# The latents' value tiles move from the fourth head's end to between the attention's first blocks

**Profiler page.** One profiled execution on the slowest core, in us unless ns is written; L12 is line 12 of the kernel. 1 busy time (PEld: TensorE's weight loads), 2 busy tenths in 40 slices (PEclk: granted clock), 3 DMA queues, 4 the chain that ended last, 5 costly groups with the idle time before them and its releaser, 6 DMA issues.

```text
span 1295.3 us, 15336 instructions
## 1 busy us (share of the span) xinstructions
PE 1257.3 (97%) x5883; PEld 999.3 (77%) x5883; DVE 686.4 (53%) x968; ACT 556.9 (43%) x849; POOL 410.3 (32%) x313
## 2 busy tenths in 40 slices
PE   7999999999999999999999998999989999999998
PEld 5777887878888888888887865565768888888886
DVE  4977444352237311221396545476458758768636
ACT  5496325352222212221465434655456455453452
POOL 4434532545555544544564332211421000000000
PEclk8999999999999999999999999999989999999999
DMA  6423121323333333332342231100215451612431
GB/s 176 148 66 86 53 74 49 114 74 114 98 98 96 98 100 92 96 99 75 110 98 81 65 82 49 49 29 22 83 33 197 123 168 34 185 42 65 146 114 65
DMA packets 193776, 118.11 MB, mean 91 GB/s; under 512 B 22740, under 2 KB 182688, under 8 KB 193320
## 3 DMA queue, kind: packets, MB, share of 16 engines
q1 hardware_dynamic: 192600, 114.17, 30.6%
q10 hardware_dynamic: 976, 2.90, 0.6%
q0 software_dynamic: 128, 0.07, 0.0%
HBM read 112.65 MB, written 4.47 MB: 90 GB/s over the span
## 4 chain that ended last, share of the span: by engine, by line
PE 83%; DVE 9%; ACT 4%; issue 2%; DMA 1%; POOL 1%; SPq 0%; DVEq 0%; ACTq 0%
PE bank L2270 15%; PE bank L2271 15%; PE bank L2272 15%; PE bank L1331 3%; PE bank L1333 3%; PE bank L1332 3%; PE aux L1343 3%; PE aux L1345 3%; PE aux L1344 3%; PE bank L1227 1%; PE aux L1167 1%; DVE al L2971 1%; PE aux L1243 1%; ACT wh L2643 1%; DVE cc L1753 1%
## 5 line engine op out<-in xcount | busy, mean ns | idle before, releaser
L2223 POOL TENSOR_TENSOR wl<-raw,wh 128x512 fp32r<-128x512 f32 (+1 forms) x282 | 382.1, 1379 | 541.8 <-ACT wh L2643 541.8
L2643 ACT CAST wh<-raw 128x1024 fp32r<-128x1024 f32 (+1 forms) x177 | 183.2, 1039 | 292.5 <-PE bank L2272 237.4
L2270 PE MATMUL bank<-ah,wh 128*128 128x512 f32 x656 | 261.5, 399 | 0.5 <-DVE craw L3053 0.4
L2272 PE MATMUL bank<-al,wh 128*128 128x512 f32 x656 | 255.7, 390 | 0.0
L2271 PE MATMUL bank<-ah,wl 128*128 128x512 f32 x656 | 255.5, 389 | 0.0
L2270 PEld LDWEIGHTS bank<-ah,wh 128*128 128x128 f32 x656 | 123.2, 188 | 30.9 <-issue 6.0
L2272 PEld LDWEIGHTS bank<-al,wh 128*128 128x128 f32 x656 | 123.1, 188 | 26.0
L2271 PEld LDWEIGHTS bank<-ah,wl 128*128 128x128 f32 x656 | 123.3, 188 | 25.7 <-issue 1.2
L998 DVE TENSOR_TENSOR y<-bank,sg 128x512 f32<-128x512 f32 x22 | 15.2, 692 | 155.9 <-PE bank L2272 150.5
L2270 PE MATMUL bank<-yh,wh 128*128 128x512 f32 x240 | 93.5, 389 | 0.0
L2271 PE MATMUL bank<-yh,wl 128*128 128x512 f32 x240 | 93.4, 389 | 0.0
(11 more groups left out here) (468 smaller groups left out, 2226.9 us busy)
## 6 DMA issues: line engine op xcount, KB each, us to landing
raw<-in_w_up SPq DMA_DIRECT2D x54, 512.0 KB, 4.0
raw<-in_w_in SPq DMA_DIRECT2D x39, 512.0 KB, 3.8
raw<-in_w_down SPq DMA_DIRECT2D x24, 512.0 KB, 3.8
raw<-in_w_gate SPq DMA_DIRECT2D x22, 512.0 KB, 3.8
raw<-in_w_out SPq DMA_DIRECT2D x16, 512.0 KB, 3.7
quad_z<-in_w_down SPq DMA_DIRECT2D x12, 512.0 KB, 4.4
raw<-in_ple_gate SPq DMA_DIRECT2D x8, 512.0 KB, 3.9
raw<-in_w_down SPq DMA_DIRECT2D x8, 384.0 KB, 3.4
```

The costliest lines, as they stand in the source:

```text
L2223: nc.gpsimd.tensor_tensor(wl[pl.slot[b]][:, half], raw[b % RAW][:, half], wh[pl.slot[b]][:, half].bitcast(F32), ALU.subtract).then_inc(wl_ ...
L2270: nc.tensor.matmul(ps, h[:, c:c + P], mh[:, k, :], start=(n == 0), stop=False)
L2272: last = nc.tensor.matmul(ps, h[:, c:c + P], ml[:, k, :], start=False, stop=(n == nk - 1))
L2643: nc.scalar.copy(wh[pl.slot[b]][:, 0:w], raw_of(b)[:, 0:w]).then_inc(wh_ready, 1)
```

**Old kernel.**

| what | before |
|---|---|
| time, median of 3 runs | 1296.7 us (1296.7 to 1298.72) |
| profiled execution, its own time | 1297.12 us |
| its span in the profile | 1295.3 us |
| granted TensorE clock, mean | 0.991 |
| busy TensorE matmul (PE) | 1257.3 us, 97% |
| busy weight load (PEld) | 999.3 us, 77% |
| busy VectorE (DVE) | 686.4 us, 53% |
| busy ScalarE (ACT) | 556.9 us, 43% |
| busy GpSimd (POOL) | 410.3 us, 32% |
| weight casts on ScalarE (L2643), x177 | 183.2 us, mean 1.039 us |
| chain of work that ended last | PE 83%, DVE 9%, ACT 4% |

**Computes.**

```python
def token_mixer(a, cos, sin, w_in, ..., q_norm, w_uq, kv_norm, w_ukv, w_out):
    proj = a @ w_in
    ...
    h_ml = mlstm_chunkwise(q_ml, k_ml, v_ml, gates[..., :ML_HEADS], gates[..., ML_HEADS:])
    h_ml = rmsnorm(h_ml, ml_head_norm.reshape(ML_HEADS, ML_V))
    h_ml = h_ml * jax.nn.sigmoid(o_ml.astype(jnp.float32)).reshape(B, S, ML_HEADS, ML_V)
    ...
    q = (rmsnorm(c_q, q_norm) @ w_uq).reshape(B, S, MLA_HEADS, MLA_NOPE + MLA_ROPE)
    kv = (rmsnorm(c_kv, kv_norm) @ w_ukv).reshape(B, S, MLA_HEADS, MLA_NOPE + MLA_V)
    ...
    h_mla = causal_block_attention(q, k, kv[..., MLA_NOPE:]).astype(a.dtype)
    return jnp.concatenate([h_ml, h_mla], axis=-1) @ w_out
```

**Change tried.** The four value tiles leave the list of steps, and the attention's first three score blocks are issued after the fourth head's step 4, ahead of its step 5. Tile 0 is now computed after the list, ahead of block 0, tile 1 after block 0, and tiles 2 and 3 after block 1. They are written to the two banks that later take the attention's outputs (`pv`), so they wait for the head's denominators (tile 0), for its numerator to have been read (tile 1), and for the copy of the tile two before (2 and 3). VectorE copies two of them after block 0's share and two after block 1's, and it scales block 1 behind the head's last step. The quarters of the first output tile move from one after each of blocks 0 to 3 to two after block 2 and two after block 3. ScalarE goes through the tiles' entries, with the weight cast that hangs on them, after it has copied block 3.

```diff
--- before.py
+++ after.py
@@ -672,8 +672,6 @@
                     if fillers:
                         MIX2_STEPS.append(fillers.pop(0))
                 if (h, s) == (H - 1, 4):
-                    MIX2_STEPS.append(("uv2", 0, 0))
-                if (h, s) == (H - 1, 5):
                     MIX2_STEPS.append(("attention_start", 0, 0))
 
                 if len(fillers) <= 9:
@@ -1139,13 +1137,25 @@
 
                 if kind == "uq2":
                     gemm("uq2", j, mov=(cqh, cql), ready=(cq_ready, 0) if j == 0 else None)
-                elif kind == "uk2":
+                else:
                     pe.wait_ge(cq_ready, 3)
                     for i in range(4):
                         gemm("uk2", i, mov=(ckh, ckl))
+
+            def latent_values(c):
+
+                t, b = pe_tile(pe, "uv2", c), pl.tiles[pl.at["uv2", 0]][2]
+                if c == 0:
+                    pe.wait_ge(dn_ready, H)
+                elif c == 1:
+                    pe.wait_ge(hm_ready, H)
                 else:
-                    b = pl.tiles[pl.at["uv2", 0]][2]
-                    by_token("uv2", lambda c: c, ckh, ckl, [b], 1, T, T)
+                    evacuated(pe, "uv2", c - 2)
+                ps, s = pv[c % 2][:, :], slice(c * P, (c + 1) * P)
+                h, l = wh[pl.slot[b]][:, T:2 * T], wl[pl.slot[b]][:, T:2 * T]
+                nc.tensor.matmul(ps, ckh[:, 0, s], h, start=True, stop=False)
+                nc.tensor.matmul(ps, ckh[:, 0, s], l, start=False, stop=False)
+                nc.tensor.matmul(ps, ckl[:, 0, s], h, start=False, stop=True).then_inc(gemm_done, 1)
 
             def scores(h, j):
 
@@ -1218,8 +1228,6 @@
                     pe.wait_ge(kf_ready, MLA_H)
                     evacuated(pe, "uq2", MLA_H - 1)
                     pe.wait_ge(mask_ready, 1)
-                if i < 3:
-                    evacuated(pe, "uv2", (i - pl.at["uv2", 0]) % NBANK)
                 if i >= 3:
                     pe.wait_ge(prob_ready, i - 2)
                 n = (ib + 1) * P
@@ -1233,8 +1241,7 @@
                 if j == 0:
                     pe.wait_ge(pt_evac, 2 * NC * (t + 1))
                     if t == 0:
-
-                        pe.wait_ge(hm_ready, H)
+                        evacuated(pe, "uv2", NC - 1)
                     if t >= 2:
 
                         pe.wait_ge(al_ready, KD * F_MIX2 + 4 + t - 1)
@@ -1254,7 +1261,6 @@
                     pe.wait_ge(pt_evac, i - 1)
                 else:
                     pe.wait_ge(dn_ready, H)
-                    evacuated(pe, "uv2", NC - 1)
                 for j in range(ib + 1):
                     last = nc.tensor.transpose(tb[i % 2][:, j * P:(j + 1) * P], pm[:, i % 3, j * P:(j + 1) * P], ident)
                 last.then_inc(at_ps, 1)
@@ -1270,7 +1276,7 @@
                     gemm(i, s, part=(int(kind[4]), 3))
                 elif kind == "latent_norms":
                     latent_norms()
-                elif kind in ("uq2", "uk2", "uv2"):
+                elif kind in ("uq2", "uk2"):
                     latents(kind, i)
                 elif kind == "attention_start":
                     for n in range(3):
@@ -1283,9 +1289,12 @@
                     pe.wait_ge(ml_sum, H)
                 gemm("wouta", m, part=(k, 4), into=aux[0])
 
+            latent_values(0)
             for i in range(NI):
                 attention(i)
-                for k in ((), (0,), (1,), (2, 3))[i % NC] if i >= NC else (i,):
+                for c in ((1,), (2, 3))[i] if i < 2 else ():
+                    latent_values(c)
+                for k in ((), (0,), (1,), (2, 3))[i % NC] if i >= NC else ((), (), (0, 1), (2, 3))[i]:
                     first_half(i // NC, k)
             for j in range(NC):
                 att_values(MLA_H // 2 - 1, j)
@@ -1512,12 +1521,9 @@
                     act.wait_ge(kr_ready, 1)
                     nc.scalar.copy(kf[64:P, j, :], krr[64:P, :]).then_inc(kf_ready, 1)
                     tile("uq2", j)
-                elif kind == "uk2":
+                else:
                     for i in range(4):
                         keys(i)
-                else:
-                    for c in range(NC):
-                        tile("uv2", c)
 
             def mlstm(h, s):
                 if s == 0:
@@ -1602,6 +1608,9 @@
                     exps(2)
             for i in range(NI):
                 turned(i)
+                if i == 3:
+                    for c in range(NC):
+                        tile("uv2", c)
                 if i == 0:
                     upper(F_MIX2, H - 1, H - 1, h32[:, 0, :], (h32_ready, H32_BASE[F_MIX2] + H))
                 elif i + 2 < NI:
@@ -1895,17 +1904,17 @@
                     latent_norms()
                 elif kind == "uq2":
                     query(i)
-                elif kind == "uv2":
-                    for c in range(NC):
-                        ps = tile("uv2", c)
-                        freed(nc.vector.tensor_copy(vt2[:, c, :], ps))
                 elif kind == "fill":
                     lower(F_MIX2, i, i, h32[:, i % 3, :])
                 elif kind == "attention_start":
                     for n in range(3):
                         maxima(n)
                     normed(0)
-                    normed(1)
+            normed(1)
+
+            def value_tile(c):
+                freed(nc.vector.tensor_copy(vt2[:, c, :], tile("uv2", c, pv[c % 2])))
+
             def first_half(m):
 
                 ps = tile("wouta", m, aux[0])
@@ -1931,6 +1940,8 @@
                     maxima(i + 3)
                 if i == 0:
                     lower(F_MIX2, H - 1, H - 1, h32[:, 0, :])
+                for c in ((0, 1), (2, 3))[i] if i < 2 else ():
+                    value_tile(c)
                 if i % NC == 1:
                     residual(i // NC)
                 if i in SPLIT_AT:
```

**Effect.** About level: a run takes 0.46% more time than it did.

| what | before | after |
|---|---|---|
| time, median of 5 runs | 1296.7 us (1294.96 to 1298.72) | 1302.65 us (1301.44 to 1304.37) |
| ratio after to before | | 1.0046, 95% interval 1.0036 to 1.0057 |
| profiled execution, its own time | 1297.12 us | 1304.37 us |
| its span | 1295.3 us | 1302.6 us |
| granted TensorE clock, mean | 0.991 | 0.986 |

First the timeline of the kernel after, from the fourth head's last values (845.68) to the first matmul of the attention's output (873.05); rows between the ones shown are left out.

A forecast was written before the change was run, and what follows sets the result against it. The prediction took TensorE to bound the stretch, with no work removed from it; idle time of 3.9 us for the old 1.9 us made 2.0 us more, so 1298.7 us, range 1295.5 to 1300.8 us.

The forecast's parts named there:

- the first scores come earlier: Right after the fourth head's last values: scores start about 3 us earlier, block 0's transposes near 847.2 instead of 850.50.
- this gain is lost to waits that the moved tiles bring: From the fourth head's end to attention's fifth block: new waits make idle time 3.9 us for the old 1.9 us.
- The wait for the head's numerator: Ahead of value tile 1: 2.7 us of VectorE and ScalarE work against 1.2 us on TensorE, 1.5 us idle.
- The wait for the copy of tile 0: Ahead of value tile 2: 2.0 us on VectorE against 0.7 us of TensorE work, 1.3 us idle.
- The wait at block 1: Block 1's probabilities follow the gate's product (0.69 us) on VectorE: some 0.5 us idle beyond tile 1's matmuls.
- the 0.6 us forecast at blocks 0 and 3: At attention's blocks 0 and 3: some 0.6 us of TensorE idle time, counted in the 3.9 us.
- nothing later takes the loss back: After the moved tiles: the 2.0 us stays, as the last of the first output tile's quarters end that much later.
- the sum: From the fourth head's end to the fifth block: 3.9 us idle for the old 1.9 us, 2.0 us more.
- the case of 1300.0 us: Block 5: weight cast (1.04 us in the mean), behind block 3's copy on ScalarE, delays exponentials in full; no chance given.
- the forecast of 3.9 us of idle time: TensorE's total idle time after the change, waits at tiles 1 and 2, block 1, and blocks 0 and 3 included.

The follow-up runs named there:

- a second trace: The changed kernel run once more with no edit, against the kernel before: 1301.72 us, ratio 1.0043 (1.0028 to 1.0058).

**Why the prediction was wrong.**

The main cause of the measured loss: TensorE now stands idle 1.63 us and 0.98 us ahead of two of the moved value tiles, and behind the first of these waits its granted clock falls from 1.00 to 0.50 (2.4 to 1.2 GHz) for about 7 us. In the traces the stretch from the fourth head's last values to the first matmul of the attention's output grows from 22.53 to 27.37 us, and all of the growth stays to the end of the kernel. With useless matmuls put into the two waits, and nothing else changed, the clock stayed at 1.00 and the stretch took 25.13 us, the kernel 1299.16 us against 1301.72 us: the clock is 2.2 us of the 4.8 us, and idle time and the weight cast are the other 2.6 us.

- That the first scores come earlier and block 0's transposes with them was right: 3.8 us behind the head's last values where it had been 7.3 us.
- That this gain is lost to waits that the moved tiles bring was right in kind and nearly in size. The wait for the head's numerator was forecast as 1.5 us and took 1.63 us. The wait for the copy of tile 0 was forecast as 1.3 us and took 0.98 us (0.74 us in a second trace), as slowed matmuls ahead of it used up some of that time. The wait at block 1 was forecast as 0.5 us and was 0.17 us, and the 0.6 us forecast at blocks 0 and 3 did not come.
- That nothing later takes the loss back was right: 4.84 us at the attention's output, 4.86 us at the end of the span.
- The step that failed is the sum. It turned 3.9 us of idle time for 1.9 us into 2.0 us, as if TensorE's own work took the same time in either order. That work was slowed as well: the matmuls of value tile 2 started 0.42 us apart, where they started 0.23 us apart once the waits had been filled. The 2.2 us of this are a term that the sum put at nothing, with no reason given, and they put the time beyond the range of 1295.5 to 1300.8 us: with the waits filled and the clock up, the kernel took 1299.16 us, inside it.
- A second term stood in the wrong place. The delay at block 5 by the weight cast was told only as the case of 1300.0 us, through late exponentials on ScalarE. It was there in both traces: TensorE waited 1.18 and 1.19 us, where it was 0.22 us before. The way was another one: GpSimd's two operations behind the cast held up a scaling on VectorE, 1.31 us instead of 0.35 us. Moving only the cast to that place in the kernel before made the stretch 0.56 us longer.
- That the forecast of 3.9 us of idle time meets the trace's 3.96 us (1.63, 0.17, 0.98 and 1.18 us) is luck: the wait at block 5 took the place of those that were smaller or did not come.

The Trainium skill, in "TensorE: Matmul & The Clock Gate", section "What's actually happening", says that the array's clock has two levels and follows how busy the engine has been lately. These traces agree: the clock was 1.00 in all of the kernel before's stretch, 0.50 behind the first of the new waits in the kernel after, and 1.00 with the waits filled. Elsewhere they do not plainly agree: ahead of the change, from 811 to 820 us, the kernel after shows TensorE busy for 9.00 of 9.00 us at a granted clock of 0.52.

Most of the loss can be undone. With the quarters of the first output tile back at one per block, so that they stand in the waits, the kernel took 1298.48 us (ratio to the kernel before 1.0013, 1.0003 to 1.0022): the waits fell to 0.88 and 0.42 us, the clock did not fall, and the stretch took 23.78 us. Taking this useful work out of that place is thus most of what made the change dear. Of the 1.25 us that are left above the kernel before, the cast's place explains about half a microsecond; the rest, 0.7 us, may be the waits that remain, but no run takes these away, so it is not shown.

**What to carry to other kernels.**

When work is moved to behind a wait, ask what the engine then does during that wait: idle time on TensorE can be paid for a second time in slower matmuls behind it (2.2 us here), so put work that needs no fresh data there first. Follow what hangs on a moved operation too: here a weight cast on ScalarE came along, and through GpSimd it held up the one VectorE operation that TensorE was waiting for.

**What the runs showed of the hardware.**

- TensorE's clock fell to 0.50 behind a wait of 1.63 us, value tile 1's three matmuls and a wait of 0.17 us, in both traces of the changed kernel, and before the next wait (0.98 and 0.74 us) began. It stayed at 1.00 behind a single wait of 1.35 us in the kernel before, and behind waits of 0.88, 0.17 and 0.42 us with the quarters put back. It also stayed at 1.00 behind a wait of 1.63 us at 818.65 in the kernel before, where matmuls followed without another wait. So the length of one wait did not decide it; what did is not shown.
- The length of a stretch at 0.50 is not fixed by the instructions: around 806 us, ahead of the change, the same kernel had one of 13.7 us in one trace and of 3.4 us in the other. From the first matmul in it to the fourth head's last values it took 38.92 and 36.07 us, 2.85 us apart.
- A scaling on VectorE from SBUF to SBUF (128x256) took 1.31 us while GpSimd worked, and 0.35 us otherwise; a copy from PSUM in the same stretch kept its 0.69 us. In the attention's first blocks, in all six traces, a slow scaling ended 0.08 to 0.22 us behind the end of a GpSimd operation, so its length went by when it started: 0.78 us or 1.31 to 1.33 us for this shape. The kernel before has such a scaling too, 1.30 us instead of 0.29 us (128x128) at 870.62, but TensorE did not wait for it. The Trainium skill, in "GPSIMD Engine Reference", section "1. Specifications", says that GpSimd shares its SBUF interfaces with VectorE, and that instructions of some modes contend; these durations agree with that, though no run shows which mode the scaling was in.
